# One phase for a prompt step and its sample step, earlier diagonals and another order of the first loads, in a hybrid pooling and mLSTM layer on eight cores

**Trace summary.** One profiled execution on the slowest core, in us unless ns is written; L12 is line 12 of the kernel. 1 busy time (PEld: TensorE's weight loads), 2 busy tenths in 40 slices (PEclk: granted clock), 3 DMA queues, 4 the chain that ended last, 5 costly groups with the idle time before them and its releaser, 6 DMA issues.

```text
span 1513.7 us, 25357 instructions; the slowest of 8 cores (1509.1 to 1513.7 us)
## 1 busy us (share of the span) xinstructions
PE 1257.3 (83%) x7304; PEld 677.8 (45%) x7432; DVE 848.8 (56%) x2028; ACT 587.3 (39%) x1041; POOL 267.0 (18%) x446
## 2 busy tenths in 40 slices
PE   0324789888798989998999899989998977878977
PEld 0112344444444544554555445545554544455443
DVE  1333757663565546754676467556755656455455
ACT  1323334345633335433443345434533445332331
POOL 0000213221112112121221121112121111111110
PEclk9977899998899999999999999999999999999889
DMA  9693443954635455444545364545444422554555
GB/s 284 211 334 103 156 165 125 307 180 162 199 126 171 140 155 179 140 146 143 178 144 171 119 198 133 168 128 175 139 153 148 169 58 89 132 161 104 113 119 135
DMA packets 68969, 240.78 MB, mean 159 GB/s; under 512 B 7807, under 2 KB 9343, under 8 KB 63589
## 3 DMA queue, kind: packets, MB, share of 16 engines
q1 hardware_dynamic: 68261, 237.06, 50.0%
q0 software_dynamic: 576, 2.10, 0.9%
HBM read 202.54 MB, written 38.69 MB: 159 GB/s over the span
## 4 chain that ended last, share of the span: by engine, by line
PE 65%; DVE 13%; issue 7%; DMA 6%; ACT 5%; SPq 2%; POOL 1%; DVEq 1%; ACTq 0%; POOLq 0%
PE ps_f L660 37%; PE ps_f L735 14%; PE ps_f L656 6%; DMA sb_xb<-x 3%; DVE sb_W L1044 2%; PE ps_st L692 2%; DMA sb_wout<-wblk 2%; PE ps_o L708 1%; DVE sb_Call L1115 1%; DVE sb_E L1042 1%; PE ps_f L629 1%; PE ps_f L638 1%; PE ps_t L723 1%; DVE sb_stt L1126 1%; DVE sb_xreg L948 1%
## 5 line engine op out<-in xcount | busy, mean ns | idle before, releaser
L660 PE MATMUL ps_f<-sb_hT,sb_ring 128*128 128x512 bf16 (+1 forms) x3361 | 747.4, 373 | 56.5 <-ACT sb_th L833 22.8
L660 PEld LDWEIGHTS ps_f<-sb_hT,sb_ring 128*128 128x128 bf16 x3456 | 329.0, 101 | 402.8 <-issue 103.9
L735 PE MATMUL ps_f<-sb_wout,sb_ycat 128*128 128x512 bf16 x992 | 228.4, 380 | 2.4 <-issue 0.5
L1212 POOL TENSOR_TENSOR sb_stt<-sb_stt,sb_mhalf 128x1 f32<-128x1 f32 x132 | 91.3, 692 | 650.8 <-DVE sb_stt L1131 642.1
L735 PEld LDWEIGHTS ps_f<-sb_wout,sb_ycat 128*128 128x128 bf16 x1024 | 98.8, 98 | 117.9 <-issue 6.7
L856 ACT ACTIVATE sb_hn<-ps_o,sb_stt 128x256 bf16<-128x256 f32 x132 | 74.0, 561 | 140.8 <-POOL sb_stt L1214 132.1
L656 PE MATMUL ps_f<-sb_ring,sb_hT 128*128 128x256 bf16 x1056 | 126.0, 274 | 1.1 <-ACT sb_kT L821 1.1
L850 ACT ACTIVATE sb_Cbf<-sb_Call,sb_dLbc 128x514 bf16<-128x514 f32 x120 | 86.0, 717 | 95.2 <-DVE sb_Call L1115 80.9
L1206 POOL TENSOR_TENSOR sb_ycat<-sb_pooled,sb_szp 128x1024 bf16<-128x1024 bf16 x32 | 69.1, 2160 | 268.0 <-DVE sb_halo L1059 121.3
L1164 DVE TENSOR_TENSOR sb_tmp<-ps_f,sb_gate_bc 128x512 f32<-128x512 f32 x64 | 44.2, 690 | 123.3 <-PE ps_t L723 67.3
L656 PEld LDWEIGHTS ps_f<-sb_ring,sb_hT 128*128 128x128 bf16 x1056 | 103.2, 98 | 19.5 <-issue 2.0
(11 more groups left out here) (139 smaller groups left out, 1451.5 us busy)
## 6 DMA issues: line engine op xcount, KB each, us to landing
sb_ring<-scr SPq DMA_DIRECT2D x168, 512.0 KB, 4.7
sb_wout<-wblk SPq DMA_DIRECT2D x41, 1024.0 KB, 12.7
sb_xb<-x SPq DMA_DIRECT2D x66, 512.0 KB, 5.5
y<-sb_xb SPq DMA_DIRECT2D x33, 512.0 KB, 5.0
scr<-sb_ring SPq DMA_DIRECT2D x28, 512.0 KB, 8.9
sb_xreg<-xT SPq DMA_DIRECT2D x56, 256.0 KB, 3.9
sb_xreg<-st_Cn SPq DMA_DIRECT2D x4, 1028.0 KB, 5.2
Cn_o<-sb_xreg SPq DMA_DIRECT2D x4, 1028.0 KB, 11.3
```

The costliest lines, as they stand in the source:

```text
L660: i = pe.matmul(bk[:, 0:N], lhsT=w[:, kc * 256 + f * 128:kc * 256 + (f + 1) * 128], rhs=hv(h)[:, kc, 0:N], start=(kc == 0), stop=(kc == 7))
L735: i = pe.matmul(bk[:, 0:512], lhsT=yv(h)[:, ec, tt * 128:(tt + 1) * 128], rhs=wout[:, ec, nh * 512:(nh + 1) * 512], start=(ec == 0), stop= ...
L1212: g.tensor_tensor(out=q[:, 12:13], in0=q[:, 9:10], in1=mhalf[:], op=ALU.pow).then_inc(S["pool_done"], tick("pool_done", "hr", n))
```

**Old kernel.**

- median of two runs: 1526.34 us (1517.01 and 1535.68)
- profiled execution, its own time: 1515.36 us
- its span, slowest core: 1513.7 us
- spans of all cores: 1509.1 to 1513.7 us
- mean granted TensorE clock, core 2: 0.945 of full speed
- busy: PE, DVE, ACT, POOL: 1257.3, 848.8, 587.3, 267.0 us
- transfers: 240.78 MB, mean 159 GB/s

**Task.**

```python
h = rmsnorm(x, g_norm) * (1 + scale) + shift            # shift, scale, gate from silu(c) @ w_ada + b_ada
xp, zp, q, k, v, o, zm, ig, fg = split(h @ w_in)        # 7 sections of 1024 columns, 2 of 4
y_pool = pool_mixer(xp, pool_buf, ...) * silu(zp)       # windows 2, 4, 8, 16, then a linear map per group
hm, (C1, n1, m1) = mlstm_sequence(q, k, v, ig, log_sigmoid(fg), C0, n0, m0)   # 4 heads, chunkwise
y_m = head_layernorm(hm) * g_head * sigmoid(o) * silu(zm)
x = x + gate * (concat(y_pool, y_m) @ w_out)
y = rmsnorm(x, g_final)
```

**Patch.**

**Pairs.** Steps 28 to 35 become four phases (28, 30, 32, 34). A phase emits five chunks in the order (s,0), (s,1), the sample chunk of s + 1, (s,2), (s,3). Its fillers are one output tile, the prompt projection of step s + 2 and the sample projection of step s + 3, in ten groups. Phase 27 gets gate(8) and the sample projection of step 29 as well. `sst` units go behind the first, second and third weighted filler of the sample chunk's groups. `CbfS` moves from ahead of the sample's A to group 3. Phase 34 holds the output tiles (6,3), (7,0), (7,1), (7,2) and the new pool rows; (8,0) and (7,3) follow it. A third set of q, k, v, gm, wX, fX and dLbc is made for the samples (partly inside hT[0]); `masks` becomes bf16 to make room, loaded through tmp and cast.

**Diagonals.** A new unit `dg` holds DVE's share of `rbc`. For h = 2 to 7 it stands at group 5, one group ahead of `rbc`; for h = 8 at group 0 of phase 27 with `rbc` at group 1; for h = 1 right ahead of `rbc`.

**First loads.** Four x tiles are loaded first (the fourth into gate_bc), then the staging buffers. The squares of group 0 come ahead of the casts. xT of group 1 is loaded at once into ycat[1] (unit `xt1`) in place of eight pieces; the x tiles 4 to 6 are loaded behind it. In step (0,0) the fills xp, zp, o (and zm behind the squares) come ahead of the `rbc` of group 1.

```diff
 def phase(self, s):
+        mine = [n for n, (q, j) in enumerate(self.chunks) if q == s or (s >= 28 and q == s + 1)]
+        if s < 34:
+            groups = self.split(self.fillers(s), 2 * len(mine))
...
+        for k, n in enumerate(mine):
+            q, j = self.chunks[n]
+            if n:
+                self.add("T", n=n - 1)
             self.add("B", n=n)
...
+            between = [[("C", dict(n=n))]]
+            if self.steps[q][0] == 8:
+                between = [[("C", dict(n=n))] + [("sst", dict(s=q, n=n, j=1))], [("sst", dict(s=q, n=n, j=2))], [("sst", dict(s=q, n=n, j=3))]]
+            self.put(groups[2 * k], s, 2 * k, between)
+            if n + 1 < len(self.chunks):
                 self.add("A", n=n + 1)
+            self.put(groups[2 * k + 1], s, 2 * k + 1, between)
...
 def fillers(self, s):
+        elif s >= 8:
+            a, ysq, fin, sty = self.out(h - 1, p)
+            pr = self.proj(s + 1 if s < 28 else s + 2)
+            seq = a[:1] + pr[:2] + a[1:] + pr[2:4] + [ysq] + pr[4:7] + [fin] + pr[7:9] + [sty] + pr[9:]
...
+        if s == 27:
+            seq += self.gate(8) + self.gate_rest(8, self.proj(29))
+        elif s >= 28:
+            seq += self.proj(s + 3)
...
 def extra(self, s, g):
-            if (s == s0 + 3 and g == 6) if h < 8 else (s == 27 and g == 0):
+            if (s == s0 + 3 and g == 5) if h < 8 else (s == 27 and g == 0):
+                out += [("dg", dict(h=h))]
+            if (s == s0 + 3 and g == 6) if h < 8 else (s == 27 and g == 1):
                 out += [("rbc", dict(h=h, u="a"))] + [("xst", dict(h=h, kc=kc)) for kc in range(3)]
...
+        if s >= 28 and g == 3:
+            out += [("CbfS", dict(s=s + 1))]
...
 def lay_out(self):
+        for k in range(4):
+            self.units += self.nrm(0, k)
         for i in range(4):
             add("cast", i=i)
             add("ada", k=i)
-        for k in range(4):
-            self.units += self.nrm(0, k)
+        add("dg", h=0)
         add("rbc", h=0, u="a")
...
+        add("xt1")
         add("gath", h=0)
...
-        seq += [(0, self.nrm(1, i)) for i in range(4)]
-        seq += [(1, [("rbc", dict(h=1, u="a"))])] + [(0, [("xst", dict(h=1, kc=kc)) for kc in range(3)])]
-        seq += pr[6:10]
...
+        seq += pr[6:12] + [(0, self.nrm(1, i)) for i in range(4)] + pr[12:]
+        seq += [(0, [("dg", dict(h=1))]), (1, [("rbc", dict(h=1, u="a"))])]
+        seq += [(0, [("ht", dict(h=1, kc=kc))]) for kc in range(8)]
...
 def sync_program(sp):
                     sp.dma_start(out=cT[:], in_=cT_d).then_inc(S["ld_c"], 16)
-                    for i in range(3):
+                    for b in range(4):
+                        xload(b)
+                    for i in range(4):
                         stage(i)
-                    for b in range(3):
-                        xload(b)
-                    stage(3)
...
+                elif kind == "xt1":
+                    sp.wait_ge(S["act_done"], at("act_done", "ht", 0, 7))
+                    for kc in range(8):
+                        sp.dma_start(out=xt0[:, kc * NT:(kc + 1) * NT], in_=xT_d[kc * 128:(kc + 1) * 128, NT:2 * NT]).then_inc(S["ld_xt1"], tick("ld_xt1", "all", by=16))
```

More of the change, by code:

```diff
@@ L94, in __init__ @@
         self.nx0 = nxt
-        self.chunks = []
-        self.first_chunk = {}
+        self.chunks = [(s, j) for s in range(28) for j in range(4)]
+        for s in range(28, 36, 2):
+            self.chunks += [(s, 0), (s, 1), (s + 1, 0), (s, 2), (s, 3)]
+        self.cid = {c: n for n, c in enumerate(self.chunks)}
+        self.par, self.prior = {}, {}
         for s, (h, p) in enumerate(self.steps):
-            self.first_chunk[s] = len(self.chunks)
-            for j in range(4 if h < 8 else 1):
-                self.chunks.append((s, j))
-        self.nx_use = 0
+            self.par[s] = 2 if h == 8 else p % 2 if h == 7 else s % 2
+            same = [q for q in range(s) if self.par[q] == self.par[s]]
+            self.prior[s] = same[-1] if same else None
         self.xuse = []
@@ L189, in nrm, with end_chunk, fillers @@
         return [("nrm", dict(h=h, i=i, b=self.new_x("nrm", h, i)))]
-    def chunk_A(self, n):
-        self.add("A", n=n)
-    def phase(self, s):
+    def end_chunk(self, s):
+        return self.cid[(s, 3 if self.steps[s][0] < 8 else 0)]
+    def fillers(self, s):
         h, p = self.steps[s]
-        nxt = s + 1 if s + 1 < len(self.steps) else None
-        base = self.first_chunk[s]
-        first = []
-        main = []
-        gates = None
-        if nxt is not None and (nxt == 1 or (nxt >= 8 and self.steps[nxt][1] == 0)):
-            gates = self.steps[nxt][0]
-            first += self.gate(gates)
+        nxt = s + 1
+        seq, main = [], []
         if s == 1:
@@ L210, in phase @@
             main += self.fold((s + 1) // 2)
-        pr = self.proj(nxt) if nxt is not None else []
         if s == 7:
-            seq = first
             later = []
@@ new lines, in fillers @@
+            pr = self.proj(nxt)
+            seq += pr[:1] + later[0:1] + pr[1:2] + later[1:2] + pr[2:4] + later[2:3] + pr[4:]
+        elif s >= 8:
+            a, ysq, fin, sty = self.out(h - 1, p)
+            pr = self.proj(s + 1 if s < 28 else s + 2)
+            seq = a[:1] + pr[:2] + a[1:] + pr[2:4] + [ysq] + pr[4:7] + [fin] + pr[7:9] + [sty] + pr[9:]
+        else:
+            seq = main + self.proj(nxt)
+        if s == 0 or (s < 28 and self.steps[nxt][1] == 0 and nxt >= 8):
+            g = self.steps[nxt][0]
+            seq = self.gate(g) + self.gate_rest(g, seq)
@@ L289, in split, with put @@
         return groups
-    def put(self, group, s, g, after_first=()):
-        pend = list(after_first)
+    def put(self, group, s, g, between):
         for kind, a in self.extra(s, g):
@@ L296, in put @@
             self.units.extend(us)
-            if w and pend:
-                self.units.extend(pend)
-                pend = []
-        self.units.extend(pend)
+            if w and between:
+                self.units.extend(between.pop(0))
     def extra(self, s, g):
@@ L375, in lay_out @@
         add("A", n=0)
-        for s in range(len(self.steps)):
+        for s in list(range(29)) + [30, 32, 34]:
             self.phase(s)
@@ L381, in lay_out, with x_home @@
                 a["u"] = self.bank(a["u"])
+    @staticmethod
+    def x_home(b):
+        if b < 3:
+            return b, None
+        if b == 3:
+            return 3, None
+        return (b - 1) % 3, b - 4 if b < 7 else b - 3
     def set_x_loads(self):
+        follows = {self.x_home(b)[1]: b for b in range(len(self.xuse))}
         units, self.units = self.units, []
-        soon = []
+        soon, start = [], []
         for kind, a in units:
@@ L466, in build @@
         th = sb("th", [128, 2, NT])
-        va = [sb("va%d" % b, [128, 4, 257], BF16) for b in range(2)]
+        va = [sb("va%d" % b, [128, 4 if b < 2 else 1, 257], BF16) for b in range(3)]
+        qT.append(qS)
+        kT.append(kS)
+        gm.append(gmS)
         E = sb("E", [128, 2, 16 + NT])
@@ L474, in build @@
         gate_bc = sb("gate_bc", [128, D])
+        xb.append(gate_bc)
         gfin = sb("gfin", [128, D])
@@ L891, in vector_program @@
             v.memset(onesf[:], 1.0)
-            for b in range(2):
+            for b in range(3):
                 v.memset(va[b][:, :, 256:257], 1.0)
```

223 lines of the change are left out of this document (96 added, 127 removed).

**Predicted.** It took the order of work on TensorE (83% busy) to set the time. Opening 27, diagonals 41 and end 29 sum to 97; 1515.4 less 97 is 1418, stated as 1420 us, range 1392 to 1465.

**Effect.** Run time went down by 6.0%.

The changed kernel takes 1428.35 us (median of 11 executions, 1427.46 to 1430.31) against 1517.18 for the kernel before: ratio 0.9399, 95% interval 0.9369 to 0.9428, so 6% faster. In some executions some cores are granted a lower clock than the others; an execution in which a whole die is over 1% slower, or whose time is over 1.5% above the kernel's fastest, is left out. The ratios here are of means of executions, each to those of the kernel before that were timed beside it (the two medians above give 0.9415), so differences of a few us between variants are read from times and traces, not from ratios. The forecast was 1420 with a range of 1392 to 1465. The profiled execution took 1428.9, its span is 1427.3; the span before was 1513.7, so 86.4 us went, where 97 were forecast.

The account below looks back on a forecast made before the run.

Parts of the forecast that it names:

- Opening: Before phase 0: transfer hole closed and fills moved ahead, first chunk at 125 instead of 152.4; 27 us, from 19 to 33.
- closed hole: Opening, 48 to 65 us: transfers almost stop; casts freed from behind tile 3's diagonal should end this, 11.8 us.
- The 14 us from landing to first chunk: Opening: from the eighth x tile's landing at 111 to phase 0's first chunk at 125, 14 us instead of 33.4.
- Diagonals: Trunk spreads: stall and half-clock work go, 7.6 us for each of groups 3 to 7, 3 for group 2; 41 us.
- the 0.86 that I held back: Group 2's spread: 0.86 us of diagonal work deducted because the vector queue is itself late there, leaving 3.
- Pairs: Merged sample-step phases near the end: each pair costs 49 us instead of 54, 54 and 57; 18 us gained.
- Rest of the end: End outside the pairs: 21 us idle falls to 10 plus 4, gain 7, plus 4 of half-clock work; 11 us.
- the 4 us of half-clock work: End outside the pairs: 4 us gained because work after the stalls no longer runs at half clock.
- (a): Opening stays transfer-bound, eighth tile lands at 118; 19 us of 27 remain, or 9; 1428 to 1438; chance 0.10.
- (b): Trunk: the diagonal's stall moves to the vector queue's next consumer; 20 us instead of 41, total 1441; chance 0.10.
- (c): End: merged phase gives nothing, as the five-chunk chain or late weights replace each wait; total 1449; chance 0.07.
- (d): Whole kernel: denser TensorE is granted a lower clock; gain gone at 0.925, 1567 us at 0.89; chance 0.04.

Follow-up runs that it names:

- order_back: Changed kernel with the first loads back in the old order and the fourth x buffer kept; 1429.0 and 1440.3 us, ratio to before 0.9460.
- dg_alone: Kernel before with only the diagonal pieces issued half a period ahead of their spreads; ratio to before 0.9689.
- cbf_g1: Changed kernel with only the last copy of the sample's state two groups earlier, its load unmoved; 1424.8 us, ratio to before 0.9398.

**Why the prediction was right or wrong.**

- **Opening, 27 us forecast, 23.8 measured (26.0 on the mean of the cores).** The closed hole was right, but of its two named cures only the buffer counts: the order of the first loads was worth nothing (order_back). The step "It is still behind blocks 16 to 19 in SP's queue, because SP reaches its issue only behind cast 15" failed: the tile was held by its issue, as its buffer came free only when the square ran at 106.45, and it then landed in 8.0 us, at 115.6 (about 113.7 on the mean) instead of 111. I had not asked what else stands behind cast 15 in the vector queue. The 14 us from landing to first chunk were 13.0. That the tile landed this near to 111 is luck, since something else held it.
- **Diagonals, 41 forecast, 45.2 in the traces.** The mechanism was right: no wait, 1.02 us, 145.4 us a group where 146 was forecast. Two terms were too small. The half-clock work behind the stall is 1.4 us a group (5.00 against 3.62) instead of 1.0, so groups 3 to 7 bring 8.0 each. Group 2 brings 5.2 instead of 3 (3.8 up to its spread, 1.4 of the 7.0 behind it), so the 0.86 that I held back there for a late vector queue did not come due. dg_alone shows that the edit does this alone.
- **Pairs, 18 forecast, 17.4 measured.** Right: 49 us each, about 1.6 us at the second state update (4.9 in three), 2.6 before the short sample fills (7.7 in three), no wait for the state copies in the pairs, no late weights.
- **Rest of the end, 11 forecast, nothing measured.** This is the step that failed, and it is as large as the whole 10.6 us by which the sum of 97 was too high (the others are 3.2 and 0.6 too high and 4.2 too low): "I leave 10 in the phase that now holds both gate chains ... and 4 in the last phase". The first was nearly right (11.1 idle), the second not: 8.1 us in front of the last matmul. "The cover gone costs at most one state copy, 1.4" had the copy late by a copy's length, but it stands on ScalarE behind two other instructions, 2.67. And the 4 us of half-clock work did not go, since every stall that stays keeps its own: TensorE's busy time in these stretches is 104.5 us against 103.4. cbf_g1 gave 3.5 of the 11 back; what frees the phase with both gate chains stays open.
- **Rivals.** (a) came in part: on the slowest core the tile landed at 115.6, nearer to its 118 than to 111, though because its issue was held and not because its transfer was; and 23.8 us were gained rather than (a)'s 19. (b) and (c) did not come: the spread found no new wait, the pairs gained. (d) did not either: with TensorE 98% busy the granted clock is still 1.00 on all eight cores, as this stretch of after shows (columns as above). The 13/16 clock of the Trainium skill ("TensorE: Matmul & The Clock Gate", Part 1) does not show in the changed kernel either.

```profile
500.00:640.00 140.00, 137.46 (x802) 74.21 (x801) 89.92 (x211) 63.27 (x110) 29.08 (x51) 1.00 0.51 159
```

**What to carry to other kernels.**

A wait for data at the head of an in-order queue holds everything behind it, on that engine and then on the engines that need its results; when a late load is found, look first at what its issue waits for, then at the queue it is put into. Put work that needs the latest transfer last in every queue, as with the zm fills here: that order, with a buffer of its own for the late tile and the late cast behind the squares, gave 20 us on top of the change. Cores reach the same point of one execution several us apart (4.8 at the first chunk of after), so it is safer to size a gain of a few us on the mean of the cores and not on one core of either run. When a stall goes, count the half-clock work behind it as well (2.4 us behind a stall of 5.6 here), and when a stall stays, do not count that work as gained.

**What was not expected of the hardware.**

- A transfer of 0.5 MB took 8.0 us from its issue with the queue nearly drained and 21.3 with it full (on the mean of the cores, up to its square, 8.8 and 20.6), and eight issues of 256 KB took SP 11.11 us while the queue was full, 0.43 to 2.79 each: an issue is not free where transfers are the bound.
- The same weight block on the same program kept TensorE waiting between 0.25 and 3.78 us on the eight cores of one execution.
